# Recurrent heads without memory tiles: sixteen projection tiles moved beside the sample rows

**Profiler page.** The page is one execution under the profiler, slowest core; times in us unless marked ns, Lnnn a source line. Parts: engine busy times, 40 slices in busy tenths (PEclk is TensorE's granted clock), DMA queues, the critical chain, the costliest instruction groups (busy, mean ns, idle before and its releaser), DMA issues.

```text
span 1420.4 us, 20112 instructions
## 1 busy us (share of the span) xinstructions
PE 1181.1 (83%) x7943; PEld 1028.1 (72%) x7943; DVE 585.8 (41%) x1105; ACT 488.6 (34%) x883; POOL 397.5 (28%) x200
## 2 busy tenths in 40 slices
PE   5668868558885688857978899996999999999998
PEld 3668768558774455534667798672699999998997
DVE  0345456887576533345441313545133333430000
ACT  4332223333244244440001444332145555543122
POOL 2212201212220233331112231552044444444442
PEclk9888677789896678875579999997799999999999
DMA  3222111123130122224416111475033333323232
GB/s 117 65 52 70 46 45 30 38 60 98 31 104 0 45 81 87 90 77 150 134 30 237 45 60 45 142 268 193 6 89 96 96 89 89 89 85 97 74 96 86
DMA packets 165331, 121.82 MB, mean 86 GB/s; under 512 B 7383, under 2 KB 154421, under 8 KB 164974
## 3 DMA queue, kind: packets, MB, share of 16 engines
q1 hardware_dynamic: 149536, 96.35, 22.5%
q10 hardware_dynamic: 12848, 14.08, 3.0%
q0 software_dynamic: 2880, 10.49, 2.7%
HBM read 111.81 MB, written 9.27 MB: 85 GB/s over the span
## 4 chain that ended last, share of the span: by engine, by line
PE 67%; DVE 15%; ACT 6%; issue 6%; DMA 2%; POOL 1%; ACTq 1%; DVEq 0%; POOLq 0%; SPq 0%
PE PS L237 41%; PE PS L912 4%; PE PS L1853 3%; PE PS L387 2%; PE PS L1342 1%; PE PS L1112 1%; DMA raw<-in_w_out 1%; PE PS L2306 1%; ACT ikc L470 1%; PE PS L249 1%; PE PS L1813 1%; PE PS L1799 1%; PE PS L1194 1%; DVE rw L314 1%; DVE tk L581 1%
## 5 line engine op out<-in xcount | busy, mean ns | idle before, releaser
L237 PE MATMUL PS<-ahi,whi 128*128 128x260 f32 (+1 forms) x1456 | 312.3, 297 | 39.7 <-DVE alo L274 18.6
L1600 POOL TENSOR_TENSOR wlo<-raw,whi 128x1024 fp32r<-128x1024 f32 x84 | 201.0, 2393 | 424.3 <-ACT whi L831 424.3
L237 PE MATMUL PS<-alo,whi 128*128 128x260 f32 (+1 forms) x1456 | 302.7, 291 | 0.0
L237 PE MATMUL PS<-ahi,wlo 128*128 128x260 f32 (+1 forms) x1456 | 302.1, 290 | 0.0
L237 PEld LDWEIGHTS PS<-ahi,whi 128*128 128x128 f32 (+1 forms) x1456 | 235.6, 198 | 44.7 <-issue 18.1
L237 PEld LDWEIGHTS PS<-alo,whi 128*128 128x128 f32 (+1 forms) x1456 | 234.7, 197 | 0.0
L237 PEld LDWEIGHTS PS<-ahi,wlo 128*128 128x128 f32 (+1 forms) x1456 | 233.5, 196 | 0.0
L831 ACT CAST whi<-raw 128x1024 fp32r<-128x1024 f32 x108 | 113.2, 1049 | 317.5 <-PE PS L237 295.6
L2690 POOL TENSOR_TENSOR wlo<-raw,whi 128x1024 fp32r<-128x1024 f32 (+1 forms) x31 | 73.1, 2360 | 312.9 <-ACT whi L2728 312.9
L2433 DVE SCALAR_TENSOR_TENSOR PS<-ub,cw,PS 128x512 f32<-128x512 f32 x44 | 33.2, 755 | 157.3 <-ACT PS L2411 157.3
L845 POOL TENSOR_TENSOR wlo<-raw,whi 128x1024 fp32r<-128x1024 f32 x18 | 42.7, 2377 | 106.4 <-ACT whi L831 106.4
(11 more groups left out here) (488 smaller groups left out, 1910.4 us busy)
## 6 DMA issues: line engine op xcount, KB each, us to landing
raw<-in_w_up SPq DMA_DIRECT2D x44, 512.0 KB, 3.8
raw<-in_w_in SPq DMA_DIRECT2D x30, 512.0 KB, 3.8
ckv<-in_cache_mem_v SPq DMA_DIRECT2D x8, 1024.0 KB, 6.0
raw<-in_w_down SPq DMA_DIRECT2D x16, 448.0 KB, 3.8
raw<-in_w_ck SPq DMA_DIRECT2D x8, 512.0 KB, 4.2
raw<-in_w_cv SPq DMA_DIRECT2D x8, 512.0 KB, 4.1
raw<-in_w_out SPq DMA_DIRECT2D x8, 512.0 KB, 4.3
ckv<-in_cache_mem_k ACTq DMA_DIRECT2D x4, 1024.0 KB, 11.1
```

The source lines that it names most:

```text
L237: ins = nc.tensor.matmul(out[0:m, half, 0:HALF], w[:, s, k, 0:m], x[:, k0 + k, half * HALF:(half + 1) * HALF], start=(first and k == 0 and ...
L1600: nc.gpsimd.tensor_tensor(wlo[:, s], raw[:, s], whi[:, s].bitcast(F32), ALU.subtract).then_inc(split_full[s], 1)
```

**Starting point.**

| what | value |
|---|---|
| time, median of 3 runs | 1425.79 us (1424.74 to 1425.98) |
| time of the profiled execution | 1422.15 us |
| its span in the profile | 1420.4 us |
| mean granted clock of TensorE | 0.871 |
| busy: PE, DVE, ACT, POOL | 83%, 41%, 34%, 28% |
| last chain, by engine: PE, DVE, ACT | 67%, 15%, 6% |

**Reference program.**

```python
def mlstm_chunk(carry, inp):                      # q, k, v, gates
    ...
    s = jnp.einsum('bhtd,bhsd->bhts', q, k) * jnp.exp(logd - m_t[..., None])
    num = g_inter[..., None] * jnp.einsum('bhed,bhtd->bhte', C, q) + jnp.einsum('bhts,bhse->bhte', s, v)
    den = g_inter * jnp.einsum('bhd,bhtd->bht', n, q) + jnp.sum(s, axis=-1)
    h = num / jnp.maximum(jnp.abs(den), jnp.exp(-m_t))[..., None]
    ...
    C_new = g_prev[..., None, None] * C + jnp.einsum('bhs,bhse,bhsd->bhed', w_s, v, k)

def sparse_attend(q, k_sel, v_sel, sel, q_pos):   # samples: 256 selected rows of the cache
    s = jnp.einsum('bqhd,bqkhd->bqhk', q, k_sel) * (DH_A ** -0.5)
    p = jax.nn.softmax(jnp.where(valid, s, -jnp.inf), axis=-1)
    return jnp.einsum('bqhk,bqkhd->bqhd', p, v_sel)

def memory_kv(mem, lp):                           # mem (1, 256, 1024), w_ck and w_cv (1024, 1024)
    hm = rms_norm(mem, lp['norm_mem'])
    k = rms_norm((hm @ lp['w_ck']).reshape(B, M, H_C, DH_C), lp['ck_norm'])
    v = (hm @ lp['w_cv']).reshape(B, M, H_C, DH_C)
    return k, v
```

**Modification.** The memory tiles, their copies and their transposes leave the heads and go into the loop over the sample rows: two for each row, one before and one behind the row's value products. In a head, TensorE issues the score of a step two steps ahead of its weighted sum, and the key products of two sample rows stand inside the head rather than behind it, in alternating banks. The loads of the weight tiles, GpSimd's subtractions and its gathers of cached rows follow the new order: all gathers of keys and the first two of values are made first. The splits of the heads' outputs (`act_split_ml`, `vec_split_y`) go from before the sample stage to behind its loop. One wait for stores moves from the copy of the ninth tile to the load of the sample state.

```diff
         def pool_satt(pool):
...
+            for b in range(B):
+                if b >= 2:
+                    pool.wait_ge(k_used, 2 * (b - 1))
+                gather("cache_k", b)
             for b in range(2):
-                gather("cache_k", b)
-            for h in range(H):
-                for t in range(4 * h + 2, 4 * h + 6):
+                pool.wait_ge(k_used, 2 * (B - 1 + b))
+                gather("cache_v", b)
+            for b in range(B):
+                for t in (2 * b + 2, 2 * b + 3):
                     pool_weights(pool, t)
...
+                if b + 2 < B:
+                    pool.wait_ge(v_used, b + 1)
+                    gather("cache_v", b + 2)
...
+        def pe_mem_step(pe, t):
+            if t:
+                pe_mem_back(pe, t - 1)
+            pe_mem_tile(pe, t)
+
+        def act_mem_step(act, t):
+            if t >= 1:
+                act_mem_tile(act, t - 1)
+            if t >= 2:
+                act_mem_out(act, t - 2)
...
         def pe_ml(pe, h):
...
-            for st in range(NTT + 1):
...
-                    pe_mem_tile(pe, NTT * h + st)
...
-                    pe_mem_back(pe, NTT * h + st - 1)
+            pe_ml_score(pe, h, 0)
+            pe_ml_score(pe, h, 1)
+            pe_ml_nd(pe, h, 0)
+            pe_ml_score(pe, h, 2)
+            pe_ml_nd(pe, h, 1)
+            pe_ml_score(pe, h, 3)
+            pe_ml_nd(pe, h, 2)
+            pe_satt_k(pe, 2 * h)
+            pe_ml_nd(pe, h, 3)
...
+            pe_satt_k(pe, 2 * h + 1)
...
         def act_ml(act, h):
...
-                    act_mem_out(act, j - 2)
...
-                if j >= 1:
-                    act_mem_tile(act, j - 1)
...
         def vec_ml(dve, h):
...
+            vec_satt_k(dve, 2 * h)
             dve.wait_ge(sig_exp, h + 1)
...
+            vec_satt_k(dve, 2 * h + 1)
             dve.wait_ge(hrs_ready, h + 1)
...
         def pe_mls(pe):
...
+                pe_mem_step(pe, 2 * b)
                 pe_satt_v(pe, b)
+                pe_mem_step(pe, 2 * b + 1)
+            pe_mem_back(pe, 15)
             pe.wait_ge(sst_ready, 1)
...
         def vec_mls(dve):
...
+            for h in range(H):
+                vec_split_y(dve, alo[:, h, 0:SEQ], z_m[:, 3 * H + h, 0:SEQ], ahi[:, h, 0:SEQ], H + h + 1)
...
         def act_mls_store(act):
...
             for b in range(B):
+                for t in (2 * b, 2 * b + 1):
+                    act_mem_step(act, t)
                 act.wait_ge(sc_in, b + 1)
...
         def act_mixers(act):
...
+            act_mls_load(act)
+            act_satt_soft(act)
+            act_mls_first(act)
+            act_mls_store(act)
             act_mem_out(act, 14)
             act_mem_tile(act, 15)
             act_mem_out(act, 15)
             act_split_ml(act)
```

More of the change, by code:

```diff
@@ L926, in act_mem_out @@
             act.wait_ge(kv_turned, t + 1)
-            if t == 8:
-                act.wait_ge(stores, 16 * 4)
             dst = mk_t if t < 8 else mv_t
@@ L1041, in pool_satt @@
             pool.wait_ge(mem_turned, 4)
+            for b in range(B):
+                if b >= 2:
+                    pool.wait_ge(k_used, 2 * (b - 1))
+                gather("cache_k", b)
             for b in range(2):
-                gather("cache_k", b)
-            for h in range(H):
-                for t in range(4 * h + 2, 4 * h + 6):
+                pool.wait_ge(k_used, 2 * (B - 1 + b))
+                gather("cache_v", b)
+            for b in range(B):
+                for t in (2 * b + 2, 2 * b + 3):
                     pool_weights(pool, t)
[L1047 to L1053, removed]
+                if b + 2 < B:
+                    pool.wait_ge(v_used, b + 1)
+                    gather("cache_v", b + 2)
         kprod = reg("kprod", [P, 2, MIX], 24928)
         def pe_satt_k(pe, b):
-            nc.tensor.matmul(pe_bank(pe, 2)[:], rowsel[:, b, :], sw[:], start=True, stop=True).then_inc(bank_full[2], 1)
+            nc.tensor.matmul(pe_bank(pe, 2 + b % 2)[:], rowsel[:, b, :], sw[:], start=True, stop=True).then_inc(
+                bank_full[2 + b % 2], 1)
         def vec_satt_k(dve, b):
@@ L1064, in vec_satt_k @@
             dve.wait_ge(skv_full[b % 2], 32 * (b // 2 + 1))
-            V(v.tensor_tensor(kprod[:], skv[:, b % 2], rd_bank(dve, 2).unsqueeze(1).to_broadcast([P, 2, MIX]), ALU.mult),
-              bank_read[2])
+            V(v.tensor_tensor(kprod[:], skv[:, b % 2], rd_bank(dve, 2 + b % 2).unsqueeze(1).to_broadcast([P, 2, MIX]), ALU.mult),
+              bank_read[2 + b % 2])
             dve.sem_inc(k_used, 2)
@@ L1185, in pe_ml_rows, with pe_ml_score, pe_ml_nd @@
                                  stop=True).then_inc(bank_full[i], 1)
+        def pe_mem_step(pe, t):
[7 more added lines that the diff above has]
+                act_mem_out(act, t - 2)
+        def pe_ml_score(pe, h, st):
+            n = SEQ - st * P
+            nc.tensor.matmul(pe_bank(pe, 2 + st % 2)[:, 0:n], z_m[:, H + h, st * P:(st + 1) * P],
+                             z_m[:, h, st * P:SEQ], start=True, stop=True).then_inc(bank_full[2 + st % 2], 1)
+        def pe_ml_nd(pe, h, s):
+            nd = PJ[0]
+            n = SEQ - s * P
+            if s == 0 and h >= 1:
+                pe.wait_ge(h_ready, h)
+            pe.wait_ge(wd_ready, NTT * h + s + 1)
+            nc.tensor.matmul(nd[:, 0, s * P:SEQ], mv_tok[:, s, h * DH:(h + 1) * DH], dd[:, s % 2, 0:n],
+                             start=(s == 0), stop=(s == NTT - 1))
+            nc.tensor.matmul(nd[:, 1, s * P:SEQ], ones[:], dd[:, s % 2, 0:n],
+                             start=(s == 0), stop=(s == NTT - 1)).then_inc(nd_done, 1)
         def pe_ml(pe, h):
@@ L1189, in pe_ml @@
                 pe_ml_rows(pe, 0)
-            nd = PJ[0]
-            for st in range(NTT + 1):
[L1192 to L1195, removed]
-                    pe_mem_tile(pe, NTT * h + st)
[L1197 to L1207, removed]
-                    pe_mem_back(pe, NTT * h + st - 1)
+            pe_ml_score(pe, h, 0)
[7 more added lines that the diff above has]
+            pe_ml_nd(pe, h, 3)
             pe.wait_ge(wv_ready, h + 1)
@@ L1322, in sync_mls @@
                 if b >= 2:
+                    for t in (2 * b, 2 * b + 1):
+                        sp_weights(sp, t)
                     sp.wait_ge(sc_stored[b % 2], 16 * (b // 2))
@@ L1326, in sync_mls @@
                 sp.dma_start(cb[:, b % 2], A["state_mlstm_c"][0, b].rearrange("h e d -> e h d")).then_inc(cs_slot[b % 2], 16)
+            for t in range(16, 18):
+                sp_weights(sp, t)
         c_stored, sc_stored = ([sem(f"{n}{i}") for i in range(2)] for n in ("c_stored", "sc_stored"))
@@ L1332, in act_mls_load @@
             act.wait_ge(ym_ready, H)
+            act.wait_ge(stores, 16 * 4)
             act.dma_start(sn[:, 0], A["state_mlstm_n"][0]).then_inc(cs_in, 16)
@@ L1446, in pe_mixers @@
                 pe_ml(pe, h)
-                for b in range(2 * h, 2 * h + 2):
-                    pe_satt_k(pe, b)
-            pe_mem_back(pe, 15)
             pe_satt_soft(pe)
@@ L1470, in act_mixers @@
             act_split_ml(act)
[L1471 to L1474, removed]
             act_satt_v(act)
@@ L1502, in vec_mixers @@
                 vec_ml(dve, h)
[L1503 to L1506, removed]
             vec_satt_soft(dve)
@@ L2568, in sync_tail @@
             sp_mem(sp)
-            for t in range(18):
+            for t in range(4):
                 sp_weights(sp, t)
```

**Effect.** Faster: a run takes 3.1% less time than it did.

The changed kernel takes 1381.65 us (1380.93 to 1382.61) against 1425.26 us of the kernel before in the same session: ratio 0.9694, 95% interval 0.9678 to 0.9711, so 43.6 us or 3.1% less. The two profiled executions differ by 39.5 us of span. The other 4 us belong to no place in the traces: the profiled execution of the kernel before was 3.1 us faster than its median, that of the changed kernel 1.0 us slower. Executions of the kernel before spread widely, from 1415.98 to 1427.45 us in the session of the experiments, while the changed kernel's four lie within 1.7 us.

What follows compares the result with a forecast made beforehand. TensorE was taken to set the pace of heads and sample stage; savings of 64 us (heads 61, splits 3) less 44 (rows 38, splits 6) gave 20, cut to 18: 1408 us, range 1382 to 1437.

Steps and rivals of the forecast that it cites:

- A row with two tiles: Sample loop: broadcasts and products shrink from 7.2 to some 4.5 us, a row costs 12 us; eight rows add 38 us.
- the forecast's strongest case for slower: Sample loop: separated tiles do not hold the clock; tile 4.6 us, row over 17 us, about 1447 us; slower 0.25.
- The heads: Recurrent mixer: without the tiles a head takes an estimated 22 us instead of 37.4; four heads save about 61 us.
- the two reasons given: Heads at 22 us: the clock will be low for part, and the samples' two key products fill gaps.
- The way to the sample loop: Between heads and sample stage: the four splits leave this way, 3 us less.
- The same splits, now behind the last tile: Behind the last tile, before the last sample values: the splits stand there now, 6 us more.
- The 2 us put on for waits on weights: Whole sum: the gain of 20 us was cut to 18 for waits on weights.

**Why the prediction was wrong.**

The kernel became faster, as forecast, but by 43.6 us where 18 were forecast, and the time of 1381.65 us lies 0.4 us below the range. The main cause of the outcome: 72 us leave the heads and the way from them to the loop over the sample rows, while the sixteen memory tiles bring back only 26 us in that loop and 8 us behind it, since they lift the loop from the lower level of TensorE's clock (1.2 GHz, a granted clock of 0.50 of the higher) to the higher (2.4 GHz, 1.00 from the second row on). The products that a row had before (its broadcasts and the attention's value products) fell from 7.2 to 3.59 us, and that pays for over half of the row's two tiles. With the tiles moved behind the loop, the rows were back at 7.2 us and 0.50 and the kernel took 1434.6 us; with unused dense matmuls added to the rows of the old kernel, a row got shorter, from 7.2 to 6.72 us, at a clock of 1.00.

- A row with two tiles: this step failed most. The forecast was right that the tiles would lift the clock, but took a row's old products at 4.5 us, a value between the two levels, and the tiles with their transposes at 7.2 us, so 12 us a row; measured from the second row on were 3.59, 6.4 and 10.02 us. Eight rows were to add 38 us and added 25.8 (57.8 to 83.6), 12 us of the error, although the first row, which begins at the lower clock, took 13.5 us. A loop of equal rows settled on one of the two levels after its first row. The Trainium skill, "TensorE: Matmul & The Clock Gate", Part 1, says that in the three kernels measured there the gate took just two settings, half and full, and none between; the stretches of 0.50 and 1.00 here agree.
- That TensorE would fall back to the lower clock between the tiles (the forecast's strongest case for slower: 4.6 us a tile, over 17 us a row, 1447 us): it didn't. From the second row on a tile took 2.9 us.
- The heads: this is the second error, 8 us. The forecast counted a head from first score to first score, the key products of two sample rows behind it included, at 37.4 us before and, by an estimate with no row under it, 22 us after. Counted that way, from the first score to the end of the last head and its key products, the four took 151.2 us before and 81.9 after, so 20.5 us a head, and 69.3 us went where 61 were forecast. Of the two reasons given, the key products do fill waits, while a clock that is low for part of the time was no new cost: over these stretches its mean was 0.80 before and 0.79 after. With the key products put back behind each head, a head took 23.9 us where it takes 19.3 (the second, between its first weighted sum and the next head's), and the way from the first score to the sample loop was 16.0 us longer. Less the splits' 2.9 us, the other 53 of the 72 us come with the absent tiles, the scores issued ahead and the alternating banks together, which no run takes apart.
- The way to the sample loop: 3 us were forecast, for the four splits of the heads' outputs that left it. It shrank by 2.9 us. Right.
- The same splits, now behind the last tile: 6 us forecast, 7.7 us added between the end of the loop and the first transpose of the residual.
- The 2 us put on for waits on weights: no tile in the loop waited for them. TensorE is busy for 83.57 of the loop's 83.60 us. The wait exists, though: with the tiles one behind the other, ScalarE's copy, split and copy hold them 4.88 us apart for 3.12 us of matmuls. Between the rows, the products run in just that gap.
- Outside these stretches nothing was forecast. The changed kernel's profiled execution lost 2.8 us before the first score, where variants with the same program up to there differ by 4.7 us, and gained 3.6 us behind the first transpose. From the first matmul of the output projection to the end the old kernel took 704.5 us in its profiled execution, the changed one 701.0 us, and the old one with extra matmuls in its rows 700.7 us, with the order behind the loop unchanged. So this part doesn't need the change's new order. In the old kernel's chain there stands one load of an output weight tile that took 17.4 us, and in that part of the other four traces' chains none; whether such loads make the spread of its executions was not tried.

In sum, by the profiled executions: 69.3 and 2.9 us gained, 33.5 us lost in and just behind the loop, and outside 2.8 us lost and 3.6 us gained: 39.5 us.

**What to carry to other kernels.**

A loop in which TensorE is busy all the time at a granted clock of 0.50 can be a place to put dense work, not to keep it away from: two tiles of 6.4 us in all made a row only 2.8 us longer here. Price such a move at the level that the loop will settle on, not at a mean of the two, and take the waits into the sum that the loop's own small products will fill: the same tiles in a block of their own took 77.5 us, and between the rows about 53. And small work of another engine that stands between two passes of a stage deserves a term of its own: the key products inside the heads instead of behind them were worth 16.0 us here.

**What the runs showed of the hardware.**

TensorE's busy share didn't tell its clock. Row broadcasts with 8 rows of contraction and products with one column kept it busy for 57.7 of 57.7 us at a granted clock of 0.50 from end to end; with dense matmuls of 128 rows by 256 columns put among them, the clock was 1.00 from the second row on, in two different kernels.

Adding 192 such matmuls to the old kernel's loop, in which TensorE was busy without a break, did not lengthen it: the loop went from about 57.8 to about 57 us.

Executions of one unchanged kernel differed by up to 0.8%: fifteen of the kernel before lay between 1415.98 us (mean granted clock 0.877) and 1427.45 us (0.868), and six with the tiles behind the loop between 1434.37 and 1435.01 us. What makes the spread is not shown.
